# Query and gate products with the tokens stationary, and all ada sums and phase-A low halves on VectorE

## The chip, the cores and the metric

The program runs on all 8 NeuronCores of one Trainium2 chip. Each core owns 64 of the 512 tokens and does the shared work on the whole sequence for itself; the cores do not exchange data. The time is the device time of the slowest core in microseconds (us). Before the change it is 400.75 us, the median of 3 runs (399.77 to 401.11).

## The reference, cut to what matters

```python
def reference(x, c, w_ada, b_ada, ...):
    ada = jax.nn.silu(c) @ w_ada[l] + b_ada[l]
    sh1, sc1, g1, sh2, sc2, g2 = jnp.split(ada, 6, axis=-1)
    h = _rmsnorm(x, norm1_g[l]) * (1.0 + sc1[:, None]) + sh1[:, None]
    z = h @ w_in[l] + b_in[l]
    mq, mk, mv, mo, mi, mf, aq, ak, av, iq, ik, iw = _split_cols(z)
    ...                      # conv, mLSTM heads (hm), index scores, top-128 keys, attention (ha)
    hm = _headnorm(hm, ...) * jax.nn.sigmoid(mo)
    y = jnp.concatenate([hm, ha], axis=-1) @ w_out[l]
    x = x + g1[:, None] * y
    h2 = _rmsnorm(x, norm2_g[l]) * (1.0 + sc2[:, None]) + sh2[:, None]
    x = x + g2[:, None] * _peer(h2, w_peer_q[l], peer_sub_keys[l], peer_u[l], peer_v[l])
    return _rmsnorm(x, final_g)
```

All is float32 with a model width of 1024. `_peer` gathers for each token 128 rows of two 16384-row tables. Products that decide a top-k are taken as three fp32r products (high x high, high x low, low x high) of operands split into a high half and a low remainder.

## The kernel before, in words

There is no scheduler: each engine has its list of instructions, written out by hand, and named semaphores order them. SP issues nearly all loads from one queue in order, so a load whose wait is not met holds every later one.

The ada vector is 40 chunks ("ada n") of 128 x 1024 floats (0.524 MB). Each chunk is multiplied by silu(c), which lies in `silu_bc` on all partitions, and summed along the row, which gives 128 ada values. VectorE does this in one instruction (`ada_sum`, L811, its trace rows carry L815). For 16 of the chunks GpSimd multiplies (`ada_times`, L443, L451) and ScalarE sums (L562, L570). Chunks 0 to 15 give the scale and shift of the first norm. Chunks 35 to 39 are loaded early, among the phase-A weights.

Phase A loops over kb, 8 blocks of 128 input features. For each kb: VectorE forms `scaled` (L852), sums the two ada chunks of the next kb (L815) and makes `hs_lo` (L857); ScalarE makes `hs_hi`, `h_own` and `wa_hi`; GpSimd makes `wa_lo` (L456). TensorE then multiplies the own queries (L1226: weights of 128 columns stationary, the 64 own tokens moving, eight products) and eighteen 512-column products (L1188 to L1190) and signals `a_done`. A weight block `wa` is 0.917 MB and has three slots, the ada chunks four.

The index stage follows: VectorE takes `qa` (L870), weighs four score products, adds them (L900, "the score"), and picks 128 keys per query in two loops (`best_keys`, L904). Beside it TensorE multiplies mLSTM queries and gates (`own_queries`, `own_gates` L1251, weights `wqo` of 0.524 MB in three slots) and values (`wv`, 0.262 MB). Then come the attention logits (`masked`, L950), the mLSTM sums `num` (L980), their norm `hm` (L1002), the two halves of `cat` (L1007, L1021), the output projection (`project` L1350, `wout` 4 x 1.049 MB), the copies of it (L1039), the routing and the gather of experts (L528): 64 slots of 1.049 MB each, eight in flight. `wq` (4 x 1.049 MB) and `wg` (4 x 1.049 MB) are loaded before and during it.

```python
if 1 <= kb < 1 + ADA_EARLY:                      # L363, SP, inside the loop over the wa blocks
    sp.dma_start(ada_early[:, kb - 1, :], ada_in[ADA_RING + kb - 1])
sp.wait_ge(S("h_low"), KB)                       # L350, wout_load
sp.wait_ge(S("h_own"), KB)
sp.wait_ge(S("ada_summed"), ADA_EARLY)
```

Of the kernel before, what the change touches and what calls it, by code (L numbers as in the profile page):

```python
# [60 lines left out]
on_pool = lambda n: ADA_FIRST <= n < ADA_FIRST + 2 or n >= ADA_WIDE and n % 2 == 0
pool_count = lambda n: ADA_EARLY + sum(on_pool(k) for k in range(n + 1))
dve_count = lambda n: sum(not on_pool(k) for k in range(n + 1))


def ada_slot(n):

    if n < ADA_WIDE:
        return n % ADA_SLOTS, n - ADA_SLOTS if n >= ADA_SLOTS else None
    if n < ADA_WIDE + WIDE_SLOTS:  # L70
        return ADA_SLOTS + n - ADA_WIDE, None
    return n % ADA_SLOTS, ADA_WIDE - ADA_SLOTS + n % ADA_SLOTS


def ada_round(n):

    before = ada_slot(n)[1]
    return 1 if before is None else ada_round(before) + 1
# [30 lines left out]
def build_layer(nc, x_in, cols_in, rows_in, ada_in, w_a, w_qo, w_v, g2_in, wout_in, wq_in, keys_in, experts, out):  # L109
# [32 lines left out]
    ada_wide = at("ada_wide", [P, WIDE_SLOTS - 1, D], A1 + 8192)  # L142
# [4 lines left out]
    ada_early = at("ada_early", [P, ADA_EARLY, D], A2 + 12288)  # L147
# [7 lines left out]
    ada_beside = at("ada_beside", [P, D], A3 + 8192)  # L155
# [21 lines left out]
    mo = at("mo", [P, M_HEADS, OWN], A4 + 24704)  # L177
    causal = at("causal", [P, T], A4 + 25728)
# [107 lines left out]
    with ctx:  # L286
# [31 lines left out]
        @block.sync
        def _(sp):
# [65 lines left out]
            for k in range(5, KB):
                if k < 7:
                    wout_load(k - 3)
                wv_load(k)
            ada_loads(4)
# [13 lines left out]
            for n in later:  # L403
                ada_load(n)
# [18 lines left out]
        def _(pool):  # L423
# [19 lines left out]
            def ada_times(n):  # L443

                if n < ADA_RING:
                    ada_full(pool, n)
                    chunk = ada_chunk(n)
                else:
                    pool.wait_ge(S(f"early_in{n - ADA_RING}"), 16)
                    chunk = ada_early[:, n - ADA_RING, :]  # L450
                pool.tensor_tensor(chunk, chunk, silu_bc[:, :], ALU.mult).then_inc(S("ada_times"), 1)  # L451

            for kb in range(KB):

                pool.wait_ge(S("wa_high"), kb + 1)
# [1150 lines left out]
```

## Time and profile before

| | |
|---|---|
| time, median of 3 runs | 400.75 us |
| profiled execution, span of its slowest core (core 5) | 406.6 us |
| spans of all eight cores in it | 397.0 to 406.6 us |
| median of die 0 (cores 0 to 3), of die 1 | 399.2, 402.1 us |
| PE busy on core 5 | 304.1 us (75%) |
| DVE busy | 255.6 us (63%) |
| ACT, POOL busy | 157.8, 155.0 us |
| HBM read | 117.26 MB |
| L815, 24 sums on VectorE | 39.9 us, mean 1690 ns |
| L456, 8 low halves on GpSimd | 15.6 us, mean 1955 ns |
| L1226, 128 passes of the own queries | 18.5 us |

The profile has no device time of its own execution beside the spans, so its span is taken as its time. Cores 4 and 5 ran at a lower mean TensorE clock there (0.759 and 0.749, the others 0.785 to 0.815) and took longest. Core 2, the longest of die 0, ended at 400.8 us, which is the median of the timed runs to 0.05 us. All rows below are therefore of core 2 where no other is named. Engines: PE is TensorE, DVE VectorE, ACT ScalarE, POOL GpSimd, SP the queue that issues loads.

### The profile page before, as it was taken

To read this page: it belongs to the slowest core of one execution; us is meant where nothing else is said; L and a number is where in the kernel's file an instruction comes from. 1 tells how busy PE (TensorE), PEld (TensorE's weight loads), DVE (VectorE), ACT (ScalarE), POOL (GpSimd) and SP (SyncE) were. 2 spreads that over 40 slices of the span, in tenths; PEclk is the share of its full clock that TensorE was granted. 3 is DMA by queue.
4 is the path that set the end of the run, shared out by engine and by line. 5 is a ranking of instruction groups with operands and counts; after the bars stand their busy time and mean duration, and the time that the engine had idled before them with its cause. 6 is when DMAs were issued, how large, how long until landed. Compare 5 with 4: busy or idle time off the path is not lost.

```text
span 406.6 us, 4540 instructions; the slowest of 8 cores (397.0 to 406.6 us)
## 1 busy us (share of the span) xinstructions
PE 304.1 (75%) x1511; PEld 207.5 (51%) x1511; DVE 255.6 (63%) x551; ACT 157.8 (39%) x393; POOL 155.0 (38%) x131
## 2 busy tenths in 40 slices
PE   6589998999999996999466588518756174666664
PEld 2478787869997784687454333205322042222222
DVE  1888899346898888748489344495444954433443
ACT  2433232349793538212147322334233242222233
POOL 2023566627379294103404523513633044232200
PEclk9999877888887887688688856986985566555556
DMA  7998999936989968896998999999999999999990
GB/s 193 354 337 289 310 328 319 316 121 210 297 259 228 288 167 239 289 289 216 266 326 282 284 344 333 346 328 343 338 340 321 318 333 336 335 339 334 341 321 32
DMA packets 22539, 117.82 MB, mean 290 GB/s; under 512 B 3570, under 2 KB 3570, under 8 KB 13042
## 3 DMA queue, kind: packets, MB, share of 16 engines
q0 software_dynamic: 9504, 67.11, 49.3%
q1 hardware_dynamic: 12434, 47.20, 37.6%
q10 hardware_dynamic: 578, 3.22, 2.3%
q8 instruction: 12, 0.20, 0.2%
q14 instruction: 11, 0.09, 0.1%
HBM read 117.26 MB, written 0.26 MB: 289 GB/s over the span
## 4 chain that ended last, share of the span: by engine, by line
DMA 39%; PE 36%; DVE 13%; issue 4%; ACT 4%; another core or an unknown queue 2%; POOL 1%; POOLq 0%; ACTq 0%; SPq 0%; DVEq 0%
DMA ring<-in_experts,expert 28%; DMA ada_raw<-in_ada 5%; DMA ring<-in_experts,half_row 4%; PE bank L1489 4%; PE bank L1188 4%; DVE ada_raw L815 4%; PE bank L1189 4%; PE bank L1190 4%; PE bank L1447 2%; PE bank L1350 2%; PE bank L1251 2%; PE bank L1245 2%; PE bank L1226 2%; DMA cols<-in_cols 2%
## 5 line engine op out<-in xcount | busy, mean ns | idle before, releaser
L1489 PE MATMUL bank<-ring,diag 128*64 128x256 f32 x512 | 103.6, 542 | 74.3 <-ACT diag L786 70.2
L1157 DVE CUSTOM_DVE_ANT_0 dot_junk<-ring,h_tok 128x1024 f32<-128x1024 f32 x64 | 77.5, 1226 | 85.1 <-DMA ring<-in_experts,expert 82.3
L528 POOL DMA_INDIRECT ring<-in_experts,expert x62 | 65.6, 1058 | 142.7 <-PE bank L1489 109.8
L1489 PEld LDWEIGHTS bank<-ring,diag 128*64 128x64 f32 x512 | 52.2, 189 | 129.9 <-issue 125.5
L782 ACT ACTIVATE gelu<-dots 128x1 f32<-128x1 f32 x64 | 12.8, 201 | 94.2 <-DVE dots L1157 94.1
L815 DVE CUSTOM_DVE_ANT_0 ada_raw<-ada_raw,silu_bc 128x1024 f32<-128x1024 f32 x24 | 39.9, 1690 | 4.6 <-DMA ada_raw<-in_ada 4.6
L456 POOL TENSOR_TENSOR wa_lo<-wa_raw,wa_hi 128x768 fp32r<-128x768 f32 x8 | 15.6, 1955 | 44.6 <-ACT wa_hi L576 44.6
L786 ACT ACTIVATE diag<-half_sum,coef 128x64 f32<-128x64 f32 x64 | 22.2, 348 | 11.2 <-PE bank L1489 8.7
L1188 PE MATMUL bank<-hs_hi,wa_hi 128*128 128x512 f32 x48 | 22.9, 476 | 2.2 <-DVE hs_lo L857 2.2
L1189 PE MATMUL bank<-hs_hi,wa_lo 128*128 128x512 f32 x48 | 21.9, 457 | 0.0
L1190 PE MATMUL bank<-hs_lo,wa_hi 128*128 128x512 f32 x48 | 21.8, 454 | 0.0
L583 ACT ACTIVATE hs_hi<-scaled,sh 128x512 fp32r<-128x512 f32 x8 | 5.8, 724 | 38.5 <-DVE scaled L852 38.5
L1226 PEld LDWEIGHTS bank<-h_own,wa_raw 128*128 128x128 f32 x128 | 18.7, 226 | 2.8 <-issue 2.2
L1226 PE MATMUL bank<-h_own,wa_raw 128*128 128x64 f32 x128 | 18.5, 308 | 1.9 <-ACT h_own L584 1.9
L783 ACT ACTIVATE coef<-gelu,gate 128x1 f32<-128x1 f32 x64 | 18.9, 295 | 2.1
L1512 PE MATMUL bank<-wg,silu_rep 128*64 128x512 f32 x32 | 18.6, 681 | 0.0
L463 POOL TENSOR_TENSOR wv_lo<-wv_raw,wv_hi 128x512 fp32r<-128x512 f32 x8 | 11.2, 1412 | 16.4 <-ACT wv_hi L594 16.4
L451 POOL TENSOR_TENSOR ada_early<-ada_early,silu_bc 128x1024 f32<-128x1024 f32 x5 | 15.8, 3153 | 0.0
L1188 PE MATMUL bank<-wv_hi,hs_hi 128*128 128x512 f32 x32 | 14.9, 464 | 0.0
L1447 PE MATMUL bank<-h2d,wq 128*128 128x128 f32 x96 | 14.7, 326 | 0.0
L471 POOL TENSOR_TENSOR taps<-taps 128x511 f32<-128x511 f32 (+2 forms) x12 | 14.2, 1185 | 1.1 <-ACT taps L610 0.5
L1189 PE MATMUL bank<-wv_hi,hs_lo 128*128 128x512 f32 x32 | 14.5, 452 | 0.0
(274 smaller groups left out, 548.9 us busy)
## 6 DMA issues: line engine op xcount, KB each, us to landing
ada_raw<-in_ada SPq DMA_DIRECT2D x28, 512.0 KB, 10.2
wa_raw<-in_w_a SPq DMA_DIRECT2D x8, 896.0 KB, 9.9
wqo_raw<-in_w_qo SPq DMA_DIRECT2D x8, 512.0 KB, 7.1
wout<-in_wout SPq DMA_DIRECT2D x4, 1024.0 KB, 8.4
wg<-in_g SPq DMA_DIRECT2D x4, 1024.0 KB
ada_wide<-in_ada SPq DMA_DIRECT2D x6, 512.0 KB, 8.7
wq<-in_wq ACTq DMA_DIRECT2D x3, 1024.0 KB, 6.6
ada_early<-in_ada SPq DMA_DIRECT2D x5, 512.0 KB, 10.9
```

The costliest lines, as they stand in the source:

```text
L528: pool.indirect_dma_start(out=ring[:, n % RING, :], out_offset=None, in_=experts, in_offset=bass.IndirectOffsetOnAxis(ap=expert[:, pair, k ...
L783: own.do(A(coef[:, n:n + 1], gelu[:, n:n + 1], ACT.Copy, scale=gate[:, pair, k:k + 1]))
L786: A(diag[:, n % 2, :], half_sum[:, 0:OWN], ACT.Copy, scale=coef[:, n:n + 1]).then_inc(S("diag"), 1)
L815: V.tensor_tensor_reduce(out=chunk, in0=chunk, in1=silu_bc[:, :], scale=1.0, scalar=0.0, op0=ALU.mult, op1=ALU.add, accum_out=ada_acc[:, n ...
L1157: V.tensor_tensor_reduce(out=dot_junk[:, n % 2, :], in0=ring[:, n % RING, 0:D], in1=h2_tok[:, :], scale=1.0, scalar=0.0, op0=ALU.mult, op1 ...
L1188: mm(dst, a_hi, b_hi, start=start, stop=False, skip_group_check=True)
L1189: mm(dst, a_lo, b_hi, start=False, stop=False, skip_group_check=True)
L1190: return mm(dst, a_hi, b_lo, start=False, stop=stop, skip_group_check=True)
L1226: mm(bank[0][:, h * OWN:(h + 1) * OWN], raw(QA + h * P), h_own[:, kb, WIN - OWN:], start=(first and h == 0), stop=last, skip_group_check=True)
L1447: ins = mm(query_bank[p % 2][:, h * P:(h + 1) * P], wq[:, p, kb, h * P:(h + 1) * P], h2d[:, kb, :, :].rearrange("p a t -> p (a t)"), start ...
L1489: ins = mm(y_bank[k][below(half), 0:D // 4], diag[:, n % 2, :], v[:, c], start=(n == 0), stop=(n == SLOTS - 1))
L1512: ins = mm(end_bank[0][below(k), :], silu_rep[:, kb, :], wg2[:, kb, c], start=(kb == 0), stop=False)
```

## The change

The own-query product has its operands exchanged: the 64 own tokens are stationary and 512 weight columns move, the lower four heads' columns into PSUM partitions 0 to 63 and the upper into 64 to 127. The result has tokens on partitions, so ScalarE copies it (`qa_tok`) and four transposes on TensorE, put between the products of the last kb, turn it back. The gates are treated alike with 256 columns (`mo_tok`, `turn_gates`). The host lays the query weights out accordingly.

All 40 ada sums are on VectorE, in the order of n, and `wa_lo` is made there too. GpSimd has neither any more, ScalarE no sums. The chunks have new homes: 0 to 19 in the ring of four, 20 to 27 in `ada_early` (8 slots where `wout` comes later), 28 to 31 in the ring, 32 to 37 in `ada_wide`, 38 and 39 in the ring. No ada chunk is loaded among the phase-A weights but those it needs. The `wq` loads move from ScalarE's queue to SP's.

```diff
+            def early_load(n):
+                if early_slot(n) == 0:
+                    sp.wait_ge(S("h_low"), KB)
+                    sp.wait_ge(S("h_own"), KB)
+                sp.dma_start(ada_chunk(n), ada_in[n]).then_inc(S(f"early_in{early_slot(n)}"), 16)
...
             def wout_load(k):
-                sp.wait_ge(S("h_low"), KB)
-                sp.wait_ge(S("h_own"), KB)
-                sp.wait_ge(S("ada_summed"), ADA_EARLY)
+                if k == 0:
+                    sp.wait_ge(S("ada_used"), AGAIN0)
...
-                if 1 <= kb < 1 + ADA_EARLY:
-                    sp.dma_start(ada_early[:, kb - 1, :], ada_in[ADA_RING + kb - 1]).then_inc(S(f"early_in{kb - 1}"), 16)
...
+                dve.wait_ge(S("wa_high"), kb + 1)
+                V.tensor_tensor(wa_lo[:, kb % 2, :], wa_raw[:, kb % WA_SLOTS, IA:], wa_hi[:, kb % 2, :].bitcast(fp32),
+                                ALU.subtract).then_inc(S("wa_low"), 1)
...
-            dve.wait_ge(S("a_done"), KB)
+            for n in range(ADA_FIRST, ADA_FIRST + 2):
+                ada_sum(n)
+            dve.wait_ge(S("tok_tr"), 1)
...
-            ada_sum(18)
-            ada_sum(19)
+            for n in range(ADA_FIRST + 2, EARLY0 + 4):
+                ada_sum(n)
...
+            ada_sum(EARLY0 + 4)
+            ada_sum(EARLY0 + 5)
             dve.wait_ge(S("idx_sum"), 1)
...
             masked(0)
-            ada_sum(20)
-            ada_sum(21)
+            ada_sum(EARLY0 + 6)
+            ada_sum(EARLY0 + 7)
...
-            ada_sum(22)
-            ada_sum(23)
+            for n in range(AGAIN0, WIDE0):
+                ada_sum(n)
...
-            ada_sum(25)
-            ada_sum(27)
+            for n in range(WIDE0, WIDE0 + 3):
+                ada_sum(n)
...
-            ada_sum(29)
+            ada_sum(WIDE0 + 3)
...
-            ada_sum(31)
-            ada_sum(33)
+            for n in range(WIDE0 + 4, ADA_ALL):
+                ada_sum(n)
...
-                for h in range(A_HEADS):
-                    mm(bank[0][:, h * OWN:(h + 1) * OWN], raw(QA + h * P), h_own[:, kb, WIN - OWN:], start=(first and h == 0),
-                       stop=last, skip_group_check=True)
+                for half in range(2):
+                    ins = mm(bank[0][below(half), :], h_own[:, kb, WIN - OWN:],
+                             wa_raw[:, kb % WA_SLOTS, QA + half * T:QA + (half + 1) * T], start=first, stop=last,
+                             skip_group_check=True)
```

In these numbers EARLY0 is 20, AGAIN0 28, WIDE0 32 and ADA_ALL 40.

On SP, from the end of the phase-A weights to the index stage, the queue before reads (`wqo`, `wv`, `wout` are the weights of queries and gates, values and output):

```order
L340 DMA wqo_raw<-in_w_qo 128x1024 x3
L330 DMA ada_raw<-in_ada 128x1024 [waits ada_used] x4
L346 DMA wv_raw<-in_w_v 128x512 x3
L353 DMA wout<-in_wout 128x2048 [waits ada_summed,h_own,h_low]
L340 DMA wqo_raw<-in_w_qo 128x1024 [waits qo_done] x3
```

and now:

```order
L361 DMA wqo_raw<-in_w_qo 128x1024 x3
L367 DMA wv_raw<-in_w_v 128x512
L344 DMA ada_raw<-in_ada 128x1024 [waits ada_used] x4
L351 DMA ada_early<-in_ada 128x1024 x4
L367 DMA wv_raw<-in_w_v 128x512 x2
L361 DMA wqo_raw<-in_w_qo 128x1024 [waits qo_done]
L351 DMA ada_early<-in_ada 128x1024
L351 DMA ada_early<-in_ada 128x1024 [waits h_own,h_low]
```

Six more ada chunks stand before the fifth `wqo` load, and the first `wout` load is gone from there.

On SP, from the last value weights to the end of the ada chunks, before:

```order
L346 DMA wv_raw<-in_w_v 128x512 [waits wv_low] x2
L330 DMA ada_raw<-in_ada 128x1024 [waits ada_summed] x2
L330 DMA ada_raw<-in_ada 128x1024 [waits ada_used] x2
L391 DMA keys<-in_keys 64x1024 x2
L330 DMA ada_beside<-in_ada 128x1024 [waits qo_done]
L330 DMA ada_wide<-in_ada 128x1024 [waits v_used]
L397 DMA wq<-in_wq 128x2048
L330 DMA ada_wide<-in_ada 128x1024 [waits v_done]
```

and now:

```order
L410 DMA keys<-in_keys 64x1024 x2
L367 DMA wv_raw<-in_w_v 128x512 [waits wv_low]
L373 DMA wout<-in_wout 128x2048 [waits ada_used]
L373 DMA wout<-in_wout 128x2048 x3
L416 DMA wq<-in_wq 128x2048 [waits v_done]
L418 DMA ada_wide<-in_ada 128x1024 x6
L344 DMA ada_raw<-in_ada 128x1024 [waits ada_used] x2
L426 DMA wq<-in_wq 128x2048 [waits ada_used] x3
```

All of `wout` now waits until sums 0 to 27 are done, and the eight last ada chunks stand behind it.

On VectorE, from the end of phase A to the score, before (`qa` the biased queries, `idx_w` the index weights):

```order
L857 SCALAR_TENSOR_TENSOR hs_lo<-scaled,sh_135,hs_hi 128x512
L870 TENSOR_TENSOR qa<-bank,cols 128x512
L815 ISA ada_raw,ada_acc<-ada_raw,silu_bc 128x1024
L879 COPY idx_w<-misc 64x4 x2
L900 SCALAR_TENSOR_TENSOR score<-bank,causal 128x512
```

and now, with one row for each run of sums:

```order
L834 TENSOR_TENSOR wa_lo<-wa_raw,wa_hi 128x768
L848 TENSOR_TENSOR qa<-bank,cols 128x512
L788 ISA ada_raw,ada_acc<-ada_raw,silu_bc 128x1024
L788 ISA ada_early,ada_acc<-ada_early,silu_bc 128x1024
L857 COPY idx_w<-misc 64x4 x2
L880 SCALAR_TENSOR_TENSOR score<-bank,causal 128x512
```

Between `qa` and `idx_w` stood two sums and stand six, two more stand before `qa`, and two between the score's parts and the score.

## Rows read from the trace of the kernel before

**Rows 1.** Span and mean granted TensorE clock of one core.
```profile
core 2: 400.8 us, clock 0.802
```
**Rows 2.** Stretches of core 2; last three columns: PE clock, DMA share, GB/s.
```profile
0.00:20.00 20.00, 10.96 (x25) 6.06 (x25) 9.60 (x19) 6.70 (x12) 2.38 (x15) 1.00 0.88 236
20.00:33.00 13.00, 11.07 (x42) 9.73 (x43) 10.77 (x18) 4.01 (x8) 4.30 (x2) 1.00 1.00 333
33.00:80.00 47.00, 40.83 (x220) 35.04 (x219) 37.45 (x43) 14.46 (x26) 25.34 (x11) 0.93 0.99 322
...
140.00:160.00 20.00, 16.23 (x84) 12.54 (x83) 16.30 (x24) 10.47 (x28) 11.85 (x5) 0.75 0.39 130
...
187.00:391.00 204.00, 120.21 (x632) 62.93 (x631) 111.69 (x284) 68.11 (x217) 73.12 (x65) 0.69 0.98 328
```
**Rows 3.** Chain that ended last on core 2, in phase A: start, us, what.
```profile
33.61 9.92 DMA ada_raw<-in_ada
```
**Rows 4.** SP's queue on core 2: start, us of issuing, instruction.
```profile
33.24 0.33 SPq L335 DMA_DIRECT2D wa_raw<-in_w_a  x1
...
90.95 3.90 SPq L340 DMA_DIRECT2D wqo_raw<-in_w_qo  x3
```
**Rows 5.** Two DMA issues in quiet stretches of core 2: KB, us to landing.
```profile
wout<-in_wout SPq DMA_DIRECT2D x1, 1024.0 KB, 5.8
wqo_raw<-in_w_qo SPq DMA_DIRECT2D x3, 512.0 KB, 4.1
```
**Rows 6.** VectorE in order of time, core 2, two ada sums of phase A.
```profile
22.75 1.22 DVE L815 CUSTOM_DVE_ANT_0 ada_raw<-ada_raw,silu_bc 128x1024 f32<-128x1024 f32 x1
...
45.79 3.35 DVE L815 CUSTOM_DVE_ANT_0 ada_raw<-ada_raw,silu_bc 128x1024 f32<-128x1024 f32 x1
```
**Rows 7.** GpSimd in order of time, core 2, beside the second of these.
```profile
44.73 3.33 POOL L451 TENSOR_TENSOR ada_early<-ada_early,silu_bc 128x1024 f32<-128x1024 f32 x1
```
**Rows 8.** TensorE in order of time, core 2; brackets: idle before and its releaser.
```profile
38.93 1.89 PE L1226 MATMUL bank<-h_own,wa_raw 128*128 128x64 f32 x16
...
44.82 1.89 PE L1226 MATMUL bank<-h_own,wa_raw 128*128 128x64 f32 x16
...
50.24 0.50 PE L1188 MATMUL bank<-hs_hi,wa_hi 128*128 128x512 f32 x1 [3.53 <-DVE hs_lo L857]
...
163.74 3.50 PE L1350 MATMUL bank<-wout,cat 128*64 128x256 f32 x16
...
167.54 5.40 PE L1350 MATMUL bank<-wout,cat 128*64 128x256 f32 x48
```
**Rows 9.** Stretch of core 2 right after that wait; columns as in group 2.
```profile
51.00:55.00 4.00, 4.00 (x12) 3.09 (x12) 3.30 (x3) 2.62 (x5) 2.35 (x2) 0.59 1.01 321
```
**Rows 10.** VectorE in order of time, core 2, marks from phase A to projection.
```profile
84.66 0.69 DVE L870 TENSOR_TENSOR qa<-bank,cols 128x512 f32<-128x512 f32 x1 [8.30 <-PE bank L1190]
...
95.44 0.69 DVE L900 SCALAR_TENSOR_TENSOR score<-bank,causal 128x512 f32<-128x512 f32 x1 [1.97 <-PE bank L1285]
...
136.83 0.68 DVE L950 CUSTOM_DVE_ANT_0 prob<-bank,score 128x512 f32<-128x512 f32 x1
...
152.63 3.23 DVE L980 SCALAR_TENSOR_TENSOR num<-mv_bias,num 64x128 f32<-64x128 f32 x4 [0.96 <-ACT num L700]
...
157.03 2.66 DVE L1002 TENSOR_TENSOR hm<-num,hrs 64x512 f32<-64x512 f32 x1
...
167.65 0.42 DVE L1021 TENSOR_TENSOR cat<-bank,cols 128x256 f32<-128x256 f32 x1 [1.36 <-PE bank L1404]
...
172.99 0.43 DVE L1039 COPY proj<-bank 128x256 f32<-128x256 f32 x1 [1.21 <-PE bank L1350]
```
**Rows 11.** VectorE in order of time, core 3, the same two steps.
```profile
154.47 1.13 DVE L980 SCALAR_TENSOR_TENSOR num<-mv_bias,num 64x128 f32<-64x128 f32 x4 [0.96 <-ACT num L700]
...
156.85 0.68 DVE L1002 TENSOR_TENSOR hm<-num,hrs 64x512 f32<-64x512 f32 x1
```
**Rows 12.** GpSimd in order of time, core 2, the second gather of experts.
```profile
186.73 0.95 POOL L528 DMA_INDIRECT ring<-in_experts,expert  x1 [2.33 <-DVEq L1140]
```

More of the change, by code:

```diff
@@ L50, with ada_ring, ada_before @@
 R_C, R_VALID, R_MV, R_G2, R_FG, R_END = 0, 1024, 1536, 2048, 3072, 4096
-ADA_SLOTS, ADA_FIRST, ADA_EARLY, ADA_ALL = 4, 2 * KB, 5, 5 * KB
-ADA_RING = ADA_ALL - ADA_EARLY
-ADA_WIDE, WIDE_SLOTS = ADA_FIRST + 2 * ADA_SLOTS, 7
-ADA_G1, ADA_SC2, ADA_SH2 = 2 * KB, 3 * KB, 4 * KB
[L61 to L78, printed above, removed]
+ADA_SLOTS, ADA_FIRST, ADA_ALL = 4, 2 * KB, 5 * KB
+EARLY0, EARLY_SLOTS = ADA_FIRST + ADA_SLOTS, 8
+AGAIN0 = EARLY0 + EARLY_SLOTS
+WIDE0, WIDE_SLOTS = AGAIN0 + ADA_SLOTS, 6
+LAST0 = WIDE0 + WIDE_SLOTS
+ADA_G1, ADA_SC2, ADA_SH2 = 2 * KB, 3 * KB, 4 * KB
+def ada_ring(n):
+    if n < EARLY0:
+        return n % ADA_SLOTS, n // ADA_SLOTS
+    if AGAIN0 <= n < WIDE0:
+        return n - AGAIN0, EARLY0 // ADA_SLOTS
+    if n >= LAST0:
+        return n - LAST0, EARLY0 // ADA_SLOTS + 1
+    return None
+def ada_before(n):
+    slot, turn = ada_ring(n)
+    if turn == 0:
+        return None
+    if n >= LAST0:
+        return AGAIN0 + slot
+    return n - ADA_SLOTS if n < EARLY0 else ADA_FIRST + slot
 WA_SLOTS, WQO_SLOTS, WV_SLOTS, RING = 3, 3, 3, 8
@@ L376, in _ @@
-            wout_load(0)
+            wv_load(0)
+            for n in range(ADA_FIRST, EARLY0):
+                ada_load(n)
+            for n in range(EARLY0, EARLY0 + 4):
+                early_load(n)
+            wv_load(1)
+            wv_load(2)
             wqo_load(3)
+            early_load(EARLY0 + 4)
+            early_load(EARLY0 + 5)
             wqo_load(4)
+            early_load(EARLY0 + 6)
+            early_load(EARLY0 + 7)
             wqo_load(5)
-            wout_load(1)
+            wv_load(3)
@@ L381, in _ @@
             wqo_load(6)
-            wv_load(3)
+            ada_load(AGAIN0)
             wqo_load(7)
             wv_load(4)
[L385 to L389, printed above, removed]
+            ada_load(AGAIN0 + 1)
+            wv_load(5)
+            ada_load(AGAIN0 + 2)
+            ada_load(AGAIN0 + 3)
+            wv_load(6)
             for side in range(2):
                 sp.dma_start(keys[64 * side:64 * side + 64, :, :], keys_in[side]).then_inc(S("keys_in"), 16)
-            sp.wait_ge(S("qo_done"), KB)
@@ L401, in _ @@
+            ada_load(LAST0)
+            ada_load(LAST0 + 1)
             sp.wait_ge(S("k_ready"), M_HEADS)
             sp.dma_start(x_own[:, :, :], x_in[:, :, OWN0:]).then_inc(S("x_own_in"), 16)
-            for n in later:
-                ada_load(n)
+            for p in range(1, PAIRS):
+                sp.wait_ge(S("ada_used"), WIDE0 + 2 * p)
+                sp.dma_start(wq[:, p, :, :], wq_in[p]).then_inc(S(f"wq_in{p}"), 16)
             def wg2_load(k):
@@ L441, in _ @@
             pool.sem_inc(S("pool_filled"), 1)
[L443 to L455, printed above, removed]
-                pool.tensor_tensor(wa_lo[:, kb % 2, :], wa_raw[:, kb % WA_SLOTS, IA:], wa_hi[:, kb % 2, :].bitcast(fp32),
-                                   ALU.subtract).then_inc(S("wa_low"), 1)
-                if kb >= KB - ADA_EARLY:
-                    ada_times(ADA_RING + kb - (KB - ADA_EARLY))
             def value_low(kb):
@@ L513, in _ @@
                                ).then_inc(S("decay_cut"), 1)
-            for n in range(22, ADA_RING):
-                if on_pool(n):
-                    ada_times(n)
             for n in range(WHOLE):
@@ L1248, in own_gates, with turn_gates @@
             def own_gates(kb):
-                for c in range(M_HEADS):
-                    ins = mm(mo_bank[:, c * OWN:(c + 1) * OWN], wqo_raw[:, kb % WQO_SLOTS, B_MO + c * P:B_MO + (c + 1) * P],
-                             h_own[:, kb, WIN - OWN:], start=(kb == 0 and c == 0), stop=(kb == KB - 1), skip_group_check=True)
+                for half in range(2):
+                    c = B_MO + half * 2 * P
+                    ins = mm(mo_bank[below(half), 0:2 * P], h_own[:, kb, WIN - OWN:], wqo_raw[:, kb % WQO_SLOTS, c:c + 2 * P],
+                             start=(kb == 0), stop=(kb == KB - 1), skip_group_check=True)
                 ins.then_inc(S("qo_done"), 1)
+            def turn_gates():
+                pe.wait_ge(S("tok_out"), 2)
+                for j in range(2):
+                    ins = tr(mo_bank[:, (2 + j) * P:(3 + j) * P], mo_tok[:, j * P:(j + 1) * P], ident[:, :])
+                ins.then_inc(S("tok_tr"), 1)
             def value_product(kb):
@@ L1360, in _ @@
             value_product(3)
+            turn_gates()
             value_product(4)
```

113 lines of the change are left out of this document (49 added, 64 removed).

## The prediction

> **What bounds the kernel now.** I read the cores first. The profiled execution's slowest core ran at a lowered TensorE clock, so I work on core 2, whose span of 400.8 us [rows 1] stands for the median of 400.75 us; the sum below is made against that span. Then the stretches of this core [rows 2]: the reader is to see where the DMA share is near 1. It is so from 20 to 80 us (phase A, 322 to 333 GB/s) and from 187 us to the end (the gather, 328 GB/s), and it is not so from 140 to 160 (0.39). The gather is a stream whose length does not change: from its second issue at 186.73 us [rows 12] to the end are 214.1 us. So the change is worth what it does to that 186.73.
>
> Third, the chain and the instructions in order of time. In phase A the chain runs through an ada chunk that took 9.92 us to land [rows 3]. VectorE's ada sum is 1.22 us when GpSimd is still and 3.35 us when GpSimd multiplies beside it [rows 6, 7]; TensorE waits 3.53 us for `hs_lo` behind such a pair [rows 8]. Between 84.66 and 172.99 us VectorE's list is the path, with the marks score 95.44, second `masked` 136.83, `num` 152.63, `hm` 157.03, `cat` 167.65, last projection copy 172.99 [rows 10].
>
> **The change, part by part.**
>
> *Queries on TensorE.* Before, 16 passes of a kb took 1.89 us [rows 8]. After, four passes of 512 columns on half the array. The nearest rows are the projection's: 48 passes of 256 columns in 5.40 us, 0.112 each, where the two halves alternate as they will here [rows 8]. Twice the columns give 0.225, four passes 0.90 us: 0.99 us saved per kb, 7.9 us in all if TensorE were the bound. If the halves don't overlap it is 1.80, a saving of nearly nothing. The gates save half as much per kb; their cover is VectorE's key selection, so I count nothing. The eighteen products stay: an unhindered round lasted 5.89 us, from the query block at 38.93 to the next at 44.82 [rows 8], so 4.9 to 5.0 after.
>
> *VectorE in phase A.* It gains `wa_lo`, 768 columns, which I bound by the 512-column and the 1024-column operations with two inputs, 0.68 [rows 10] and 1.22 us [rows 6], and take at 0.95. It loses the contention: GpSimd has nothing to do there. A round is two sums 2.44, `wa_lo` 0.95, two 512-column steps 1.4 and about 0.6 of small ones: 5.4 us.
>
> *DMA in phase A.* A round loads 0.917 + 2 x 0.524 = 1.97 MB, at 322 GB/s 6.1 us. That is above 5.0 and 5.4: phase A becomes a pure stream, and so does what follows, since the chunks 16 to 25 now stand on the way to the score. Bytes up to chunk 25: x 2.10, ada 26 x 0.524 = 13.63, wa 7.34, four wqo 2.10, three wv 0.79, together 25.96 MB. Moved by 33 us: 20 us at 236 and 13 us at 333 GB/s [rows 2], 9.05 MB, which is all that is issued by then, since the next weight block waits for the first `a_done` (33.24 before [rows 4]). I restart the stream at 34.0. The other 16.9 MB at 322 GB/s end at 86.5. A landing needs more than the bytes: 0.524 MB take 4.1 us, 1.049 MB 5.8 [rows 5], so 1.6 us of transfer and 2.5 of tail. Chunk 25 is there at 89.0, summed at 90.2, the score comes at 90.6. That is 4.8 us before 95.44. VectorE's own list ends there too: the last weight block lands at (17.83 - 9.05) / 0.322 + 34 + 2.5 = 63.8, two rounds of steps later `qa` begins near 75; before, 10.8 us lay between it and the score, about 3 of them idle (1.97 in [rows 10]), and six more sums take 7.3, hence 90. So a faster stream alone would gain little here. The fourth wqo load waits for the first gate block (90.95 before [rows 4], 6.3 us behind the end of phase A), so about 80, where the stream still has work until 82.
>
> *From the score to the second `masked`.* The same VectorE work with two sums as before: 136.83 becomes 132.0.
>
> *The new wait.* `wout` now waits for sum 27, which ends there, and behind it on SP's queue stand wq 0 and chunks 32 to 39; nothing else is left to load from about 109 us on, so the queues idle for some 23 us. From 132.0 the chunks 32 to 34 need 4.19 + 1.05 + 1.57 = 6.82 MB: 20.8 us at 328 GB/s and the tail of 2.5, hence 155.3; sum 34 ends at 156.5. Behind these three sums on VectorE stands `num`, which began at 152.63. VectorE itself could begin it near 148, 4.8 us earlier than before: in front of it stand seven sums of 1.22 (8.5 us) where there were four, two of them at up to 3.35 (up to 9.1). So it waits about 8 us, and TensorE with it.
>
> *Less contention behind it.* `num` and `hm` took 3.23 and 2.66 us beside GpSimd's multiplications; on core 3 1.13 and 0.68 us without [rows 10, 11]. From `num` to the end of `hm` that is 156.85 + 0.68 - 154.47 = 3.1 us. `hm` ends at 159.6 instead of 159.69.
>
> *The last sums.* Behind `cat` stand four sums (4.9 us) and small steps 0.7 where there were two, then both copies 0.85: 6.4 us from the end of `cat`, against 172.99 + 0.43 - 168.07 = 5.35. That is 1.1 us later. The wq loads behind the stream land near 165 and later, ahead of their use at 182 and after; if that cover were gone it would show as waits of TensorE in the routing, off the first gather.
>
> *Sum.* Score -4.8, new wait and lost contention +4.7, last sums +1.1: +1.0 on 400.8, **401.8 us**. Ends: the stream at the best row, 333 GB/s instead of 322 and 328, ends phase A 0.9 us and the wait 0.3 us earlier, 400.6; with gaps of 2 us more in the stream and 20.8 us become 22.3 in the burst it is 405.3.
>
> **Rivals.**
>
> *The middle wait is short (faster, 396).* Without any wait for chunks 32 to 34 `num` would begin near 148 and the time be 394; with 2 us left of it, 396. For it: 140 to 160 has a DMA share of only 0.39 before, so the pipe is free. Against: what is to pass in it now is 6.8 MB in one go, and no row of 20 us or more is above 333 GB/s.
> The Trainium skill (DMA: Bandwidth & Descriptors, section "Anatomy of one DMA — SWDGE (gpsimd) path") puts a transfer at about 2.0 us plus its bytes at 436 GB/s. By that the 6.82 MB would land 17.6 us after their issue and the time would be an estimated 396; the landings here (1.7 us for another 0.524 MB, 308 GB/s [rows 5]) agree with the fixed part and not with the rate.
>
> *TensorE's clock falls in each round (slower, 408).* A stream of 6.1 us per round leaves TensorE 1.1 us without work in each. After the 3.53 us wait of [rows 8] its granted clock was 0.59 over the next 4 us, so mostly the lower level of 1.2 GHz [rows 9]. If that came in every round, a round would take about 7 us instead of 6.1, its late `a_done` would hold the weight slots and with them the stream, seven rounds lose 6.3 us: 408. It decides as soon as the products of a round exceed 6.1 us. Against: over the whole of phase A, waits included, the clock was 0.93 with 40.8 of 47 us busy [rows 2], and 5.0 of 6.1 is 82% busy.
> [...]
>
> *The halves don't overlap.* Then TensorE needs 5.9 us per round, still under 6.1: up to 1 us, 402.5.
>
> **How the numbers follow.** Forecast 401.8 with its own range of 400 to 405: 0.48. Short wait, 396: 0.32. Clock, 408: 0.17. No overlap: 0.03. What can be told from no change here is 0.3%, 399.55 to 401.95. Faster: 0.30 of the short wait and 0.02 of the forecast's low end, 0.32. Same: 0.23 of the forecast and 0.02 of the short wait, 0.25. Slower: 0.23 + 0.17 + 0.03 = 0.43. The range, with 1 in 10 beyond each end: 393.5 to 408.
>
> **What would show it.** Phase A: ada sums all near 1.22 us, `qa` near 74 us, the query passes near 0.22 us each. The score near 90 us with VectorE waiting for `ada_early` chunks before it; if it comes before 88 both the stream and VectorE are faster than I think. DMA share near 0 from about 110 to 132 us and near 1 from there to the gather. VectorE waiting 8 to 9 us in all for `ada_wide` chunks before `num`: under 4 us speaks for the first rival. A PE clock under 0.85 from 33 to 70 us would speak for the second. The second gather issue near 187.7 us. I am wrong in the main point if `num` does not wait for DMA.

## The result: slower, and the profile after

The changed kernel takes 412.11 us (median of 4 runs, 410.01 to 412.75) where the kernel before took 400.93 on the same chip (4 runs, 399.77 to 401.55): a ratio of 1.0285, interval 1.0254 to 1.0316. The forecast was 401.8, range 393.5 to 408.0.

The cores come first, as in [rows 1]: span, then mean TensorE clock.

```profile
core 0: 399.7 us, clock 0.783
...
core 2: 408.5 us, clock 0.775
core 3: 409.8 us, clock 0.776
...
core 7: 400.3 us, clock 0.784
```

Both dies have early and late cores, 10 us apart on die 0 and 6 us on die 1, at nearly the same clock (0.775 to 0.808). The device time of this execution is 411.54 us, 1.7 above the span of its slowest core. I read core 2 again, because the forecast was worked out on it.

Its stretches, columns as in [rows 2]:

```profile
33.00:80.00 47.00, 43.37 (x177) 28.50 (x177) 31.98 (x57) 14.46 (x25) 0.00 (x0) 0.96 0.91 294
80.00:95.00 15.00, 10.43 (x47) 6.06 (x46) 13.90 (x23) 8.60 (x16) 6.08 (x4) 0.78 0.98 308
110.00:138.00 28.00, 23.88 (x91) 16.28 (x90) 26.05 (x43) 13.70 (x26) 18.71 (x17) 0.85 0.21 61
118.00:132.00 14.00, 13.27 (x49) 9.94 (x50) 12.92 (x27) 5.71 (x12) 10.91 (x13) 0.76 0.00 1
140.00:160.00 20.00, 18.57 (x94) 15.58 (x94) 7.41 (x17) 5.17 (x12) 0.00 (x0) 0.67 0.98 297
```

The DMA share (last column but one) is 0.21 from 110 to 138 us, 0.00 within that from 118 to 132, and 0.98 from 140 to 160, where it was 0.39 [rows 2]. VectorE (third engine) is busy 7.41 of those 20 us. That is the idle pipe and the burst that the forecast described.

VectorE of core 2 in order of time, the marks of [rows 10]; brackets hold the idle time before an instruction and what ended it:

```profile
76.14 0.69 DVE L848 TENSOR_TENSOR qa<-bank,cols 128x512 f32<-128x512 f32 x1
...
90.44 1.22 DVE L788 CUSTOM_DVE_ANT_0 ada_early<-ada_early,silu_bc 128x1024 f32<-128x1024 f32 x1 [0.19 <-DVE zk L873]
91.59 5.85 DVE L788 CUSTOM_DVE_ANT_0 ada_early<-ada_early,silu_bc 128x1024 f32<-128x1024 f32 x1
97.38 0.68 DVE L880 SCALAR_TENSOR_TENSOR score<-bank,causal 128x512 f32<-128x512 f32 x1
...
138.71 0.68 DVE L931 CUSTOM_DVE_ANT_0 prob<-bank,score 128x512 f32<-128x512 f32 x1
...
160.48 1.23 DVE L788 CUSTOM_DVE_ANT_0 ada_wide<-ada_wide,silu_bc 128x1024 f32<-128x1024 f32 x1 [8.60 <-DMA ada_wide<-in_ada]
162.01 1.23 DVE L788 CUSTOM_DVE_ANT_0 ada_wide<-ada_wide,silu_bc 128x1024 f32<-128x1024 f32 x1 [0.30 <-DMA ada_wide<-in_ada]
163.44 1.23 DVE L788 CUSTOM_DVE_ANT_0 ada_wide<-ada_wide,silu_bc 128x1024 f32<-128x1024 f32 x1 [0.20 <-DMA ada_wide<-in_ada]
164.59 1.13 DVE L961 SCALAR_TENSOR_TENSOR num<-mv_bias,num 64x128 f32<-64x128 f32 x4
166.98 0.68 DVE L983 TENSOR_TENSOR hm<-num,hrs 64x512 f32<-64x512 f32 x1
```

Two things stand out. `num` waits 8.60 + 0.30 + 0.20 = 9.1 us for chunks, as forecast; SP's queue shows what was ahead of them, issued when sum 27 had released the place of the output weights (start, us of issuing):

```profile
138.82 3.00 SPq L373 DMA_DIRECT2D wout<-in_wout  x4
141.86 0.48 SPq L416 DMA_DIRECT2D wq<-in_wq  x1
142.38 3.88 SPq L418 DMA_DIRECT2D ada_wide<-in_ada  x6
```

And `qa` is 8.5 us earlier than in [rows 10], but `score` is 1.9 us later: sum 25, two rows ahead of it, took 5.85 us instead of 1.22. GpSimd of core 2 beside that sum:

```profile
90.47 2.19 POOL L496 TENSOR_TENSOR rows<-rows,causal 4x448 f32<-4x448 f32 x1 [1.32 <-ACT rows L624]
92.62 2.50 POOL L467 TENSOR_TENSOR wv_lo<-wv_raw,wv_hi 128x512 fp32r<-128x512 f32 x2
95.09 4.46 POOL L475 TENSOR_TENSOR taps<-taps 128x511 f32<-128x511 f32 x3
```

The last two rows have no bracket: GpSimd went from one kind to the next without a gap, and sum 25, begun at 91.59, ends at 97.44, inside the third. On core 0, an early core, the same two sums and the score:

```profile
88.51 2.01 DVE L788 CUSTOM_DVE_ANT_0 ada_early<-ada_early,silu_bc 128x1024 f32<-128x1024 f32 x1 [0.41 <-DMA ada_early<-in_ada]
90.45 2.29 DVE L788 CUSTOM_DVE_ANT_0 ada_early<-ada_early,silu_bc 128x1024 f32<-128x1024 f32 x1
92.67 0.68 DVE L880 SCALAR_TENSOR_TENSOR score<-bank,causal 128x512 f32<-128x512 f32 x1
```

There they took 2.01 and 2.29 us. Cores 0, 1 and 4 show this pattern (1.97 to 2.17 and 2.28 to 2.29), the other five that of core 2 (1.22 or 1.23, then 5.78 to 5.88). The score comes at 92.7 to 97.6 us.

### The profile page after: what moved, and what is told of

The parts are those of the page before. It is cut to its first block, busy times and chain, and to the rows that moved or that the text cites. A ratio compares the mean times of both kernels' runs of the same rounds, so it can differ in the third digit from the quotient of the medians.

```text
span 409.8 us, 4279 instructions; the slowest of 8 cores (399.5 to 409.8 us)
## 1 busy us (share of the span) xinstructions
PE 289.2 (71%) x1389; PEld 180.2 (44%) x1389; DVE 257.9 (63%) x585; ACT 146.1 (36%) x369; POOL 109.0 (27%) x110
## 4 chain that ended last, share of the span: by engine, by line
DMA 49%; DVE 22%; PE 15%; issue 5%; ACT 4%; another core or an unknown queue 2%; SPq 1%; POOLq 0%; POOL 0%; DVEq 0%; ACTq 0%
DMA ring<-in_experts,expert 27%; DMA ada_raw<-in_ada 7%; PE bank L1485 6%; DMA ada_wide<-in_ada 5%; DMA ada_early<-in_ada 4%; DMA ring<-in_experts,half_row 4%; DVE score L891 3%; DVE best L889 3%; PE bank L1443 2%; DVE ada_raw L788 2%; DVE ada_early L788 2%; DMA cols<-in_cols 2%; DVE ada_wide L788 1%; PE bank L1317 1%
## 5 line engine op out<-in xcount | busy, mean ns | idle before, releaser
L526 POOL DMA_INDIRECT ring<-in_experts,expert x62 | 67.5, 1088 | 172.7 <-PE bank L1485 108.7
L788 DVE CUSTOM_DVE_ANT_0 ada_raw<-ada_raw,silu_bc 128x1024 f32<-128x1024 f32 x26 | 31.2, 1223 | 12.9 <-DMA ada_raw<-in_ada 12.7
L1167 PE MATMUL bank<-hs_hi,wa_hi 128*128 128x512 f32 x48 | 20.9, 434 | 5.3 <-DVE wa_lo L834 5.3
L1169 PE MATMUL bank<-hs_lo,wa_hi 128*128 128x512 f32 x48 | 19.7, 411 | 0.0
L1168 PE MATMUL bank<-hs_hi,wa_lo 128*128 128x512 f32 x48 | 19.7, 410 | 0.0
L475 POOL TENSOR_TENSOR taps<-taps 128x511 f32<-128x511 f32 (+2 forms) x12 | 16.2, 1353 | 0.6
L1167 PEld LDWEIGHTS bank<-hs_hi,wa_hi 128*128 128x128 f32 x48 | 9.7, 201 | 14.6 <-DVE hs_lo L830 9.5
L788 DVE CUSTOM_DVE_ANT_0 ada_early<-ada_early,silu_bc 128x1024 f32<-128x1024 f32 x8 | 14.3, 1801 | 0.9 <-DMA ada_early<-in_ada 0.7
L1167 PE MATMUL bank<-wv_hi,hs_hi 128*128 128x512 f32 x32 | 14.6, 455 | 0.0
L1443 PEld LDWEIGHTS bank<-h2d,wq 128*128 128x128 f32 x96 | 13.5, 229 | 0.5 <-issue 0.5
L1169 PE MATMUL bank<-wv_lo,hs_hi 128*128 128x512 f32 x32 | 13.5, 421 | 0.0
```

The source lines that it names most:

```text
L475: ins = pool.tensor_tensor(acc, acc, taps[:, c % 2, back, 0:T - back], ALU.add)
L526: pool.indirect_dma_start(out=ring[:, n % RING, :], out_offset=None, in_=experts, in_offset=bass.IndirectOffsetOnAxis(ap=expert[:, pair, k ...
L788: V.tensor_tensor_reduce(out=chunk, in0=chunk, in1=silu_bc[:, :], scale=1.0, scalar=0.0, op0=ALU.mult, op1=ALU.add, accum_out=ada_acc[:, n ...
L1167: mm(dst, a_hi, b_hi, start=start, stop=False, skip_group_check=True)
L1168: mm(dst, a_lo, b_hi, start=False, stop=False, skip_group_check=True)
L1169: return mm(dst, a_hi, b_lo, start=False, stop=stop, skip_group_check=True)
```

## The experiments

The theories: **A**, GpSimd's work on the value weights holds up the sums 24 and 25, which the change put ahead of the score. **B**, `num` waits for the `ada_wide` chunks because 4.2 MB of output weights and 1 MB of query weights pass before them, after the pipe stood idle. **C**, TensorE's clock or the new products cost the time. Ratios are to the kernel before on the same chip; I turn them into times with 400.75 us where an expectation is compared.

**GpSimd waits for the score.** A wait is added, nothing taken away.

```diff
             value_low(0)
+            pool.wait_ge(S("score_ready"), 1)
             pool.wait_ge(S("gate_rows"), 1)
```

> The changed kernel, but GpSimd's list stands still after its first low half of the value weights until the score is complete, so that the sums 24 and 25 have nothing beside them. Theory A (in the changed kernel GpSimd's operations hold up the sums 24 and 25: 2.0 and 2.3 us on some cores, 1.2 and 5.85 on the others, and the score, the release of wout and the end come later by the same time): both sums 1.22 us on every core, score at 89 to 93 us instead of 92.7 to 97.6, second masked step and second gather earlier by 2 to 4.6 us, the cores closer together, about 408. Rival B (the wait in the middle sets the time, and a score that comes earlier only lets VectorE wait longer for DMA): the sums shorter, but num no earlier, 411 to 412. Rival C (TensorE's low clock of 0.66 to 0.72 between 80 and 95 us is what makes the changed kernel late): no change beyond 1 us.

Measured: ratio 1.0153 (1.0100 to 1.0206), so 406.9 us, 5.2 less than the changed kernel. Core 2 again, VectorE:

```profile
90.62 1.23 DVE L789 CUSTOM_DVE_ANT_0 ada_early<-ada_early,silu_bc 128x1024 f32<-128x1024 f32 x1 [0.21 <-DMA ada_early<-in_ada]
...
93.38 1.22 DVE L789 CUSTOM_DVE_ANT_0 ada_early<-ada_early,silu_bc 128x1024 f32<-128x1024 f32 x1 [1.53 <-DMA ada_early<-in_ada]
...
94.53 0.68 DVE L881 SCALAR_TENSOR_TENSOR score<-bank,causal 128x512 f32<-128x512 f32 x1
```

With GpSimd still, both sums take 1.2 us on all eight cores. The longest waits for a chunk that are left ahead of the score are 1.53 us here and 2.50 on core 3. The load of that chunk stands behind the fourth `wqo` load, which waits for the first gate block; it was issued at 82.83 us on core 2, and the DMA share was 0.75 from 82 to 84 us, 0.27 on core 3. So the order of the queue has a part in this wait; no run changed it.

The score comes at 90.4 to 94.5 us over the cores, 2.5 us earlier in their mean. A holds, and both rivals are out: B as the only cause, because the time falls with the score, and C, because it falls by more than 1 us. The time falls by more than the score does; the two intervals together are some 2.5 us wide either way, and the rest was not taken apart. `num` still waits 7.1 to 10.5 us for its first chunk.

**The `ada_wide` chunks ahead of the output weights.** SP's queue alone is changed.

```diff
-            for k in range(4):
-                wout_load(k)
             sp.wait_ge(S("v_done"), NT)
-            sp.dma_start(wq[:, 0, :, :], wq_in[0]).then_inc(S("wq_in0"), 16)
             for n in range(WIDE0, LAST0):
                 sp.dma_start(ada_chunk(n), ada_in[n]).then_inc(S(f"early_in{n - WIDE0}"), 16)
+            sp.dma_start(wq[:, 0, :, :], wq_in[0]).then_inc(S("wq_in0"), 16)
+            for k in range(4):
+                wout_load(k)
             ada_load(LAST0)
```

> The changed kernel, but on SP's queue the six ada_wide chunks and the first query weights stand ahead of the output weights instead of behind them, so they wait for the value products alone and not for sum 27. Theory B (num waits 6 to 10 us for ada_wide because 4.2 MB of wout and 1.05 MB of wq pass first, after the queues stood idle): the wait for ada_wide ahead of num falls to under 1 us, num comes at about 150 to 156 us instead of 157 to 167, and TensorE, which no longer idles there, has the projection's first products at about 2.0 us for 16 instead of 3.7: 400 to 403. Rival (the output weights, now last, are the next late thing): TensorE waits for wout ahead of the projection by 3 us or more and the time is 405 to 409. Theory A alone: 411 to 412, as the score is untouched.

Measured: 1.0079 (1.0049 to 1.0109), so 403.9 us, 8.2 less than the changed kernel and 0.9 above the 400 to 403 expected; as measured on its chip it is 402.26 against 399.29 for the kernel before. VectorE of core 2, from the first of the three sums to `num`:

```profile
152.49 1.23 DVE L787 CUSTOM_DVE_ANT_0 ada_wide<-ada_wide,silu_bc 128x1024 f32<-128x1024 f32 x1
153.64 1.22 DVE L787 CUSTOM_DVE_ANT_0 ada_wide<-ada_wide,silu_bc 128x1024 f32<-128x1024 f32 x1
154.79 1.22 DVE L787 CUSTOM_DVE_ANT_0 ada_wide<-ada_wide,silu_bc 128x1024 f32<-128x1024 f32 x1
155.93 1.12 DVE L960 SCALAR_TENSOR_TENSOR num<-mv_bias,num 64x128 f32<-64x128 f32 x4
```

No bracket is left: the wait of 9.1 us is gone, and `num` begins 8.7 us earlier. B holds. The rival is there in part: TensorE now waits for `wout` on four cores, 0.57 to 2.64 us. On core 2 its first 16 products then still take 3.68 us, nearly twice the 1.95 us that they take on core 3.

```profile
164.39 3.68 PE L1344 MATMUL bank<-wout,cat 128*64 128x256 f32 x16 [2.64 <-DMA wout<-in_wout]
```

**Both.** The two edits in one kernel.

> Both edits in one kernel: GpSimd waits for the score, and the ada_wide chunks are loaded ahead of wout. If A and B are two separate costs, they add: 412.1 less 4 less 10 gives 396 to 399, under the kernel before. If they overlap, it is what the wide chunks alone give, 400 to 403. If neither is the cause, 410 to 412.

Measured: 0.9918 (0.9882 to 0.9955), so 397.5 us, 14.6 less than the changed kernel. Within the intervals the two savings add (5.2 + 8.2 = 13.4), and the result is 0.8 per cent below the kernel before, with an interval that ends below 1. The score is at 89.2 to 93.8 us, `num` at 143.8 to 149.6.

**The old products in the changed kernel.** Sums, homes and queues as changed.

```diff
-                for half in range(2):
-                    ins = mm(bank[0][below(half), :], h_own[:, kb, WIN - OWN:],
-                             wa_raw[:, kb % WA_SLOTS, QA + half * T:QA + (half + 1) * T], start=first, stop=last,
-                             skip_group_check=True)
...
+                for h in range(A_HEADS):
+                    mm(bank[0][:, h * OWN:(h + 1) * OWN], raw(QA + h * P), h_own[:, kb, WIN - OWN:], start=(first and h == 0),
+                       stop=last, skip_group_check=True)
...
-            A(qa_tok[:, :], bank[0][:, :], ACT.Copy).then_inc(S("tok_out"), 1)
```

> The changed kernel with the query and gate products as in the kernel before (weights stationary, 64 columns, no copies and no transposes); sums, homes and queue orders stay as changed. Theory (phase A is a DMA stream, and behind it the chunks 16 to 25 set the score): a round takes 5.9 instead of 5.0 us of TensorE's time, qa comes 1 to 4 us later, the score 0 to 2 us later, 412 to 414. Rival C' (the products with tokens stationary are themselves what made it slower, by copies, transposes and a TensorE that idles more): 405 to 409.

Measured: 1.0229 (1.0176 to 1.0283), so 409.9, below the 412 to 414 expected; the interval overlaps that of the changed kernel (1.0254 to 1.0316). `qa` came at 73.3 to 78.0 us, no later than with the new products (71.9 to 76.5) by more than 1.5. The shorter products set nothing in phase A that `qa` would show, and they are not what made the kernel slow in the main. By itself this pair of intervals would still allow them a cost of up to some 4.7 us; the next two experiments narrow that.

**The new products alone in the kernel before.** The same edit the other way round, with the copies and transposes, everything else as before.

> The kernel before with one part of the change alone: query and gate products with tokens stationary, their copies and transposes. All sums, homes, queue orders and GpSimd's work are those of the kernel before. Theory (phase A before is held by the DMA stream and by sums beside GpSimd's multiplications, not by TensorE; what follows is VectorE's list): a query block 1.0 instead of 1.7 us on TensorE, but qa at most 3 us earlier than 84.7 and the score at most 2 us earlier than 95.4; 398 to 401 where the kernel before has 400. Rival (TensorE bounds phase A, 0.7 to 0.9 us of eight rounds come off): qa 6 us earlier, 394 to 396. Rival (the products cost time): 402 to 404.

Measured: 1.001 (0.9977 to 1.0043), no difference. `qa` came at 78.7 to 85.2 us over the cores (83.2 to 86.2 in the profile of before), so on some cores it was earlier by more than the 3 us that I allowed. On core 2 this gain was kept up to the gather of experts: `qa` came 5.1 us earlier, and the second gather was issued at 181.60 instead of 186.73, although `num` lay beside GpSimd's multiplications for longer than in [rows 10]:

```profile
147.23 5.28 DVE L988 SCALAR_TENSOR_TENSOR num<-mv_bias,num 64x128 f32<-64x128 f32 x4
```

But the time is that of the slowest core. On cores 5 and 6, the last two at the second gather (187.54 and 188.79 us), `qa` came at 85.2 and 82.8. One profile of each kernel doesn't show whether the products moved core 2 or whether it was an early core in this execution.

**Both waits mended, old products.**

> The kernel with both waits mended (GpSimd waits for the score, ada_wide chunks ahead of wout, 0.992 of the kernel before) but with the products of the kernel before. Theory (the products are worth nothing here, phase A and the chunks up to the score are a DMA stream): the same ratio, 0.99 to 0.995, qa and score as there (72 to 77 and 89 to 94 us). Rival (with the waits gone the products' 0.9 us per round show): ratio 1.00 to 1.01, score 2 to 5 us later.

Measured: 0.9939 (0.9912 to 0.9966), against 0.9918 with the new ones; the intervals overlap widely. With the waits gone the products are still worth nothing that can be measured.

**Low halves of the phase-A weights on GpSimd again**, in the kernel with both waits mended and the new products.

```diff
-                dve.wait_ge(S("wa_high"), kb + 1)
-                V.tensor_tensor(wa_lo[:, kb % 2, :], wa_raw[:, kb % WA_SLOTS, IA:], wa_hi[:, kb % 2, :].bitcast(fp32),
-                                ALU.subtract).then_inc(S("wa_low"), 1)
...
+            for kb in range(KB):
+                pool.wait_ge(S("wa_high"), kb + 1)
+                pool.tensor_tensor(wa_lo[:, kb % 2, :], wa_raw[:, kb % WA_SLOTS, IA:], wa_hi[:, kb % 2, :].bitcast(fp32),
+                                   ALU.subtract).then_inc(S("wa_low"), 1)
```

> The kernel with both waits mended, but the low halves of the phase-A weights are again GpSimd's, beside VectorE's sums. Theory (phase A is a stream, VectorE has spare time in a round): sums beside GpSimd go up to 2.9 us again, VectorE's round stays near 5.5 us, qa and score at most 1.5 us later, 395 to 398. Rival (it is the end of the contention in phase A that brought qa from 84.7 to 74 us): a round takes 1 us longer or more, qa 5 us later or more, 400 to 404.

Measured: 0.9924 (0.9891 to 0.9957), against 0.9918 without this edit: the same. On core 1 a sum beside the low halves is slow again, but a later one waits for its chunk, and there the time is given back. VectorE:

```profile
54.30 2.52 DVE L793 CUSTOM_DVE_ANT_0 ada_raw<-ada_raw,silu_bc 128x1024 f32<-128x1024 f32 x1 [0.26 <-DMA ada_raw<-in_ada]
...
69.83 1.23 DVE L793 CUSTOM_DVE_ANT_0 ada_raw<-ada_raw,silu_bc 128x1024 f32<-128x1024 f32 x1 [3.83 <-DMA ada_raw<-in_ada]
```

`qa` came at 72.3 to 77.5 us. So phase A is held by its loads here, not by which engine forms these halves.

**Six sums in VectorE's gaps**, on top of the queue edit (without GpSimd's wait): 24 to 27 behind the third masked step, 28 and 29 between the decay steps.

> The ada_wide chunks ahead of wout as before in these experiments, GpSimd without its wait, and six sums placed where VectorE stands idle: 24 to 27 behind the third masked step instead of two ahead of the score and two behind the first masked step, 28 and 29 between the two decay steps. Theory (what stands ahead of the score on VectorE's list is on the path, and the gaps ahead of the decay steps, 1.65 and 2.65 us, can take sums): score at 86 to 90 us instead of 89 to 94, with no sum beside GpSimd there, num at 141 to 148, 391 to 394. Rival (the list behind the score only becomes longer by what was taken from ahead of it, or TensorE sets the masked steps): 396 to 399.

Measured: 0.994 (0.9905 to 0.9976), so 398.3 us and the rival: no better than both edits. The score came at 87.1 to 92.3 us, 1.5 to 2.1 earlier, but `num` at 144.2 to 149.6, as there. What was taken from ahead of the score came back behind it.

**The output weights in two parts**, on top of both edits.

```diff
-                if k == 0:
+                if k == 3:
+                    sp.wait_ge(S("ada_used"), EARLY0 + 5)
+                elif k == 0:
...
+            wout_load(3)
+            wout_load(2)
             sp.wait_ge(S("v_done"), NT)
```

> The kernel with both waits mended, and the output weights in two parts: the two quarters whose places the chunks 21 to 24 leave are loaded behind sum 24, from about 90 us on, ahead of the wait for the value products; the other two stay behind sum 26 and 27. Theory (with the wide chunks first, the burst after the idle stretch is still 8.3 MB and its end, wout, is the next late thing: TensorE waits 0.5 to 3.5 us for it on five of the eight cores): DMA share between 110 and 120 us above 0, no wait for wout ahead of the projection, its first products at 1.95 us on every core, slowest core 2 to 4 us earlier: ratio 0.98 to 0.987, 392 to 395. Rival (2.1 MB more ahead of chunks 28 to 31 and the value weights make these late): value products 2 us later or more, ratio 0.99 to 1.0.

Measured: 0.9939 (0.9907 to 0.9971): the mechanism is as expected, the gain is not there. On core 2 the pipe is full between 110 and 120 us, where the DMA share was 0.24 without the split. TensorE of core 6 with both edits alone, and then with the split:

```profile
158.72 3.68 PE L1345 MATMUL bank<-wout,cat 128*64 128x256 f32 x16 [3.11 <-DMA wout<-in_wout]
```
```profile
156.93 1.95 PE L1349 MATMUL bank<-wout,cat 128*64 128x256 f32 x16
```

The wait is gone on all eight cores, and the first 16 products take 1.95 us on each. But the latest second gather issue is at 184.7 us, on core 6, where it was 183.9, on core 5, without the split: the cores whose score was late, 92 to 95.6 us, end last in both, whether or not they wait for `wout`. Why they are late up to the score, and not the same ones in every run, stays open. The traces show where it begins: with both edits alone the DMA share from 33 to 36 us is 0.03 to 0.15 on the four late cores and 0.62 to 0.95 on the four others, and the next weight block, which waits for the first `a_done`, is issued at 33.4 to 33.9 us on the late cores and at 32.1 to 33.0 on the others. With the split the share is 0.00 to 0.20 on the three latest cores and 0.59 to 0.71 on the others.

## Why the prediction was wrong, step by step

Core 2, in us:

| step | forecast | measured | difference |
|---|---|---|---|
| start to the score (`qa` 75, 76.14) | 90.6 | 97.38 | +6.8 |
| score to the second masked step | 41.4 | 41.3 | -0.1 |
| second masked step to `num` | 24.5 | 25.9 | +1.4 |
| `num` to the end of `hm` | 3.1 | 3.1 | 0 |
| end of `hm` to the second gather (27.04 before, and 1.1) | 28.1 | 28.6 | +0.5 |
| second gather to the end | 214.1 | 212.2 | -1.9 |

The second gather was issued here, 28.65 us behind the end of `hm` at 167.66:

```profile
196.31 0.94 POOL L526 DMA_INDIRECT ring<-in_experts,expert  x1 [2.35 <-DVEq L1119]
```

The differences make 6.7 us, the whole of 408.5 against 401.8. The last row is luck, and hides 1.9 us of the miss. The forecast called the length of the gather constant, and it isn't: from the second gather to the end are 207.5 to 213.6 us over the cores here, 212.8 to 215.8 in the profile of before. What changes it was not examined.

**The step that failed** is in "DMA in phase A": "Chunk 25 is there at 89.0, summed at 90.2, the score comes at 90.6". It gave sum 25 its undisturbed 1.2 us. Of the 6.8 us, 5.85 - 1.22 = 4.6 are GpSimd's; the experiment that keeps GpSimd still takes 5.2 us off the time of the slowest core. The step before it, "GpSimd has nothing to do there", is right for phase A, where I checked it: the ring sums have a mean of 1221 ns, the `ada_early` sums of 1826:

```profile
L788 DVE CUSTOM_DVE_ANT_0 ada_raw<-ada_raw,silu_bc 128x1024 f32<-128x1024 f32 x26 | 31.0, 1221 | 13.8 <-DMA ada_raw<-in_ada 13.8
L788 DVE CUSTOM_DVE_ANT_0 ada_early<-ada_early,silu_bc 128x1024 f32<-128x1024 f32 x8 | 14.5, 1826 | 0.6 <-DMA ada_early<-in_ada 0.3 <-DVE zk L873 0.2
```

The eight include the two that the change moved to 88 to 97 us, where GpSimd starts on the value weights. I had used the contention between the two engines as a price that the change saves, [rows 6, 7], and did not ask for each moved sum what GpSimd does at its new place.

The other 2.2 us of the 6.8 lie ahead of sum 24. `qa` came 1.1 us later than forecast, behind sums 16 and 17, which waited 5.40 and 0.34 us for their chunks; the sums behind it waited 0.84 and 0.31 us:

```profile
73.42 1.23 DVE L788 CUSTOM_DVE_ANT_0 ada_raw<-ada_raw,silu_bc 128x1024 f32<-128x1024 f32 x1 [5.40 <-DMA ada_raw<-in_ada]
...
78.80 1.23 DVE L788 CUSTOM_DVE_ANT_0 ada_raw<-ada_raw,silu_bc 128x1024 f32<-128x1024 f32 x1 [0.84 <-DMA ada_raw<-in_ada]
```

Here the forecast had the stream too fast: it moved 294 GB/s between 33 and 80 us on core 2, 291 to 323 over the cores, where I took 322. Its DMA share was 0.91 on core 2, and 294 / 0.91 = 323 GB/s, so the rate was as forecast and an estimated 4 us of the 47 had gaps. Most of them stand at two weight blocks that waited for `a_done`: a share of 0.57 from 33 to 36 us, where the block was issued at 33.07, and of 0.66 and 0.62 from 57 to 63, where it was issued at 59.39. The forecast allowed for the first by its restart at 34.0; the second was missing from the sum.

**Right:** the queries' price (0.90 forecast for four passes, 1.01 from the start of a query block to the next instruction below), and with it that the halves overlap, that loads and not an engine hold phase A (DMA share 0.91 to 0.97), the idle pipe, though on core 2 only from about 116 us and not 109, the wait of 8 to 9 us ahead of `num` and its size, the cheaper `num` and `hm`, and the last sums (end of `cat` to the last copy 6.0 us, forecast 6.4). The faster rival, a short middle wait, is out. The queries' saving was set too high: [rows 8] gives 1.89 us of busy time, but the next product began 1.70 us after the block's start (38.93 and 40.63 in that trace), so a block saves 0.69 us, not 0.99. That costs nothing here, because TensorE doesn't hold phase A.

```profile
64.61 1.08 PE L1205 MATMUL bank<-wa_raw,h_own 128*64 128x512 f32 x4
65.62 0.50 PE L1167 MATMUL bank<-hs_hi,wa_hi 128*128 128x512 f32 x1
```

A rule of the Trainium skill (DMA: Bandwidth & Descriptors, "Anatomy of one DMA — SWDGE (gpsimd) path"), which the page has for a single transfer on GpSimd's path, gave an estimate of 17.6 us for that burst from SP's queue; it took 24.6, from the first issue at 138.82 to the start of the sum of chunk 34 at 163.44, and the measurement decides. The forecast's own sum had 23.3.

**The clock rival** did not come in each round, as its 408 needs: the granted clock was 0.96 from 33 to 80 us on core 2 and 1.00 on six of the eight cores. But it came once on the two others, cores 2 and 6. On core 2 it followed a wait of 2.65 us, TensorE first, then two stretches:

```profile
53.41 0.47 PE L1167 MATMUL bank<-hs_hi,wa_hi 128*128 128x512 f32 x1 [2.65 <-DVE wa_lo L834]
```
```profile
54.00:57.00 3.00, 3.00 (x9) 2.34 (x8) 1.60 (x3) 1.66 (x3) 0.00 (x0) 0.55 0.99 357
57.00:60.00 3.00, 3.00 (x13) 1.76 (x11) 2.96 (x7) 0.00 (x0) 0.00 (x0) 0.89 0.66 247
```

The eighteen products from 53.41 took 5.9 us, those of the round before 4.3, so `a_done` came an estimated 1.6 us late. The last weight block waits for it, hence the issue at 59.39 and the second gap above. On all eight cores `qa` follows that issue by 16.7 to 17.9 us. So one such fall may be most of the 2.2 us above on core 2; no experiment separates it from the late chunks. The clock fell later too, to 0.78 from 80 to 95 us; no run held the clock up, but two edits that leave the products alone gave back all that the change had cost.

**The last 3.6 us**, from 408.5 to 412.1, are a smaller fault of method: I set core 2's span equal to the median time. The time is that of the slowest core, 1.3 us later here, 1.7 us lie outside the spans, and 0.6 are this execution against the median.

## What to carry to other kernels

When work moves from one engine's list to another's, write beside each moved instruction what the other engines do at its new place, not only at its old one: a saving from less contention in one stage was paid back in the next. Where a load is tied to the release of a buffer, look at what stands behind it in its queue: moving six small loads ahead of four large ones that wait was worth 2 per cent, and ended a stretch in which VectorE had nothing to do. And a part that shortens an engine's busy time in a stage that its loads hold, as these products do, was worth nothing here that could be measured.

## What the runs showed of the hardware

**A VectorE instruction can lose to several GpSimd instructions in a row.** Sum 25 needs 1.22 us alone. On core 2 it began at 91.59 and ended at 97.44; in that time GpSimd finished the `rows` addition, both `wv_lo` and part of the three `taps` additions, back to back. It lost 4.6 us, not the length of one of them (1.25 us for a `wv_lo`). On core 0 `rows` had begun before sum 24 (88.31 against 88.51) and took 1.12 us; sum 24 took 2.01, and the two `wv_lo`, of 1.25 us each on core 2, took 4.26 together beside the end of sum 24 and sum 25, which took 2.29. On core 2 sum 24 had begun first (90.44 against 90.47), and `rows` took 2.19. From the start of sum 24 to the score are 6.94 us on core 2 and 4.16 on core 0: the same code and 2.8 us apart.

All eight cores fall into these two patterns by which engine was ahead, by 0.02 to 0.24 us. The profiles of two other kernels in which GpSimd still runs beside these sums, the one with the `ada_wide` chunks first and the changed kernel with the old products, agree: over the three, sum 25 took 5.02 to 5.88 us on the 17 cores where sum 24 began before `rows`, and 1.63 to 2.29 on the 7 where it began after.

The Trainium skill (SBUF — State Buffer, "Who interferes with whom") says that a VectorE instruction with two inputs in SBUF contends with a GpSimd instruction that reads SBUF, and that whichever starts first holds the shared ports while the other is fully blocked. The trace agrees on who wins; that the loser also stays blocked over the winner's next instructions is this trace's.
